# Two causal attentions worked on by pairs of heads, with probabilities scaled on GpSimd

### What is the reference?

```python
# first block, second layer (16 heads; k and v gathered at the selected keys)
logits = jnp.einsum('bqhd,bqkhd->bhqk', qb, kg).astype(f32) * att_scale
logits = jnp.where(valid, logits, -jnp.inf)
p = jax.nn.softmax(logits, axis=-1).astype(vg.dtype)
return jnp.einsum('bhqk,bqkhd->bqhd', p, vg)
...
# second block (8 heads): three dilated branches, merged by their maxima
scores = jnp.einsum('brhnqd,brhnkd->brhnqk', qb, kk) * (ATT_HEAD_DIM ** -0.5)
scores = scores + alibi[None, None, :, None]
scores = jnp.where(valid[None, None, None], scores, -jnp.inf)
m = jnp.max(scores, axis=-1)
p = jnp.exp(scores - m[..., None])
den = jnp.sum(p, axis=-1)
num = jnp.einsum('brhnqk,brhnkd->brhnqd', p, vv.astype(jnp.float32))
```

### What was edited?

- The attentions go over pairs of heads. The logits of the two heads, which lie in rows 0 to 63 and 64 to 127 of the operands, are issued in alternation, into five PSUM banks. The value products of a pair use only the head's own 64 columns and write rows 0 to 63 or 64 to 127 of one PSUM bank; they are issued in alternation too.
- The scaling of the probabilities moves from ScalarE to GpSimd, which does it between two stretches of its weight splits.
- The 20 transposes of a pair go through two PSUM banks in five pieces of 512 columns. VectorE copies pieces 0, 2 and 4 out, ScalarE pieces 1 and 3.
- The high and low parts of the output are written for a pair at once (128x512) and not for a head (64x512).
- The probabilities have six buffers and not three, the transposed ones five of 512 columns and not two of 1280.

The old bodies of the functions are shown above, so most of the removed lines are left out here.

```diff
-        BLOCKS = [3, 2, 0, 1]
         P_AT = {3: 0, 2: 4 * P, 0: 7 * P, 1: 8 * P}
-        L_AT = {3: (0, 0), 2: (1, 0), 0: (1, 3 * P), 1: (2, 0)}
-
-        T_AT = {0: (3, 0), 1: (4, 0), 3: (4, 3 * P), 2: (5, 0)}
-        PT_AT = {kb: (bank - 3) * T + c for kb, (bank, c) in T_AT.items()}
         N_P = P * TB * (TB + 1) // 2
-        PR_BUFS, PT_BUFS = 3, 2
+        PR_BUFS, PIECES = 6, 5
+
+        LOGITS = [(0, 3), (1, 3), (0, 2), (1, 2), (0, 1), (1, 0), (1, 1), (0, 0)]
+        L_AT = {(0, 3): (0, 0), (1, 3): (1, 0), (0, 2): (2, 0), (0, 0): (2, 3 * P), (1, 2): (3, 0), (1, 0): (3, 3 * P),
+                (0, 1): (4, 0), (1, 1): (4, 2 * P)}
+        MASKS = [(0, 3), (1, 3), (1, 2), (1, 0), (0, 2), (0, 0), (0, 1), (1, 1)]
+        NTH_MASK = {which: n + 1 for n, which in enumerate(MASKS)}
+        BANK_FULL = {bank: max(n + 1 for n, which in enumerate(LOGITS) if L_AT[which][0] == bank) for bank in range(5)}
+        BANK_READ = {bank: max(NTH_MASK[which] for which in LOGITS if L_AT[which][0] == bank) for bank in range(5)}
+
+        TURNED = [[(0, 0, tb) for tb in range(4)],
+                  [(0, 1, 1), (0, 1, 2), (0, 1, 3), (0, 3, 3)],
+                  [(0, 2, 2), (0, 2, 3), (1, 2, 2), (1, 2, 3)],
+                  [(1, 0, tb) for tb in range(4)],
+                  [(1, 1, 1), (1, 1, 2), (1, 1, 3), (1, 3, 3)]]
+        PT_AT = {(0, 0): (0, 0), (0, 1): (1, 0), (0, 3): (1, 3 * P), (0, 2): (2, 0), (1, 2): (2, 2 * P),
+                 (1, 0): (3, 0), (1, 1): (4, 0), (1, 3): (4, 3 * P)}
+        PV_BANK, T_BANK = 5, 6
 
...
+            def piece_out(self, j, k):
+
+                return (self.pt_act, 2 * j + k // 2 + 1) if k % 2 else (self.pt_dve, 3 * j + k // 2 + 1)
+
+            def probs(self, j, s):
+
+                return self.pr[(2 * j + s) % PR_BUFS]
 
         def attn_tensor(pe, a, banks_free=None):
 
-            def logits(h):
-                rows = slice(HD * (h % 2), HD * (h % 2 + 1))
-                for k, tb in enumerate(BLOCKS):
-                    bank, c = L_AT[tb]
-                    if h and tb != 0:
-                        pe.wait_ge(a.masked, TB * (h - 1) + {3: 1, 2: 3, 1: 4}[tb])
+            def logits(j, these):
+                for n in these:
+                    s, tb = LOGITS[n]
+                    rows = slice(HD * s, HD * (s + 1))
+                    bank, c = L_AT[s, tb]
+                    if j:
+                        pe.wait_ge(a.masked, 8 * (j - 1) + BANK_READ[bank])
+                    if (s, tb) == (1, 1):
+                        pe.wait_ge(a.L_ready, 8 * j + LOGITS.index((0, 1)) + 1)
                     keys = (tb + 1) * P
-                    last = pe.matmul(ps[:, bank, c:c + keys], a.qT[rows, h // 2, tb * P:(tb + 1) * P], a.kT[rows, h // 2, 0:keys],
...
+                    pe.matmul(ps[:, bank, c:c + keys], a.qT[rows, j, tb * P:(tb + 1) * P], a.kT[rows, j, 0:keys],
+                              start=True, stop=True).then_inc(a.L_ready, 1)
+
+            def turn(j, k):
+                n = PIECES * j + k
+                if n >= 2:
+                    pe.wait_ge(*a.piece_out((n - 2) // PIECES, (n - 2) % PIECES))
+                for m, (s, kb, tb) in enumerate(TURNED[k]):
+                    p = P_AT[tb] + kb * P
+                    last = pe.transpose(ps[:, T_BANK + n % 2, m * P:(m + 1) * P], a.probs(j, s)[:, p:p + P], ident)
+                last.then_inc(a.pT_ready, 1)
+
+            def values(j):
+
+                def product(s, kb, start, stop):
+                    k, c = PT_AT[s, kb]
+                    n, h = T - kb * P, 2 * j + s
+                    return pe.matmul(ps[HD * s:HD * (s + 1), PV_BANK, kb * P:T], a.val[:, kb, h * HD:(h + 1) * HD],
+                                     a.pt[k][:, c:c + n], start=start, stop=stop)
+
+                pe.wait_ge(*a.piece_out(j, 2))
+                pe.wait_ge(*a.piece_out(j, 3))
+                if j:
+                    pe.wait_ge(a.o_done, j)
+                for kb in (0, 2):
+                    for s in range(2):
+                        product(s, kb, kb == 0, False)
+                pe.wait_ge(*a.piece_out(j, 4))
+                for kb in (1, 3):
+                    for s in range(2):
+                        last = product(s, kb, False, kb == 3)
                 last.then_inc(a.pv_done, 1)
 
-            logits(0)
-            logits(1)
+            logits(0, range(4))
             if banks_free is not None:
                 pe.wait_ge(*banks_free)
+            logits(0, range(4, 8))
+            logits(1, range(8))
+            for j in range(a.pairs):
+                more = j + 2 < a.pairs
+                pe.wait_ge(a.scaled, TB * (2 * j + 1))
+                turn(j, 0)
+                turn(j, 1)
+                if more:
+                    logits(j + 2, (0, 1))
+                pe.wait_ge(a.scaled, TB * (2 * j + 2))
+                turn(j, 2)
+                if more:
+                    logits(j + 2, (2, 3))
+                turn(j, 3)
+                if more:
+                    logits(j + 2, (4, 5))
+                turn(j, 4)
+                if more:
+                    logits(j + 2, (6, 7))
+                values(j)
+
+        def attn_scalar(act, a):
+            def exps(j, s, blocks):
+                h = 2 * j + s
+                for tb in blocks:
+                    act.wait_ge(a.masked, 8 * j + NTH_MASK[s, tb])
+                    p, n = a.probs(j, s)[:, P_AT[tb]:P_AT[tb] + (tb + 1) * P], h * TB + tb
+                    last = act.activation(p, p, ACT.Exp, bias=a.nmax[:, n:n + 1], scale=-1.0, accum_out=a.den[:, n:n + 1])
+                return last
+
+            def turned_out(j, k):
+                if j and k == 1:
+                    act.wait_ge(a.pv_done, j)
+                n = PIECES * j + k
+                act.wait_ge(a.pT_ready, n + 1)
+                act.activation(a.pt[k][:], ps[:, T_BANK + n % 2, :], ACT.Copy).then_inc(a.pt_act, 1)
+
+            def high(j):
+                act.wait_ge(a.pv_done, j + 1)
+                act.activation(a.hi[:, j, :], ps[:, PV_BANK, :], ACT.Copy).then_inc(a.o_hi, 1)
+
+            for s in range(2):
+                exps(0, s, (3, 2, 1, 0)).then_inc(a.p_ready, 1)
+            for j in range(a.pairs):
+                more = j + 1 < a.pairs
+                if j:
+                    high(j - 1)
+                turned_out(j, 1)
+                if more:
+                    exps(j + 1, 0, (3, 2))
+                turned_out(j, 3)
+                if more:
+                    exps(j + 1, 0, (1, 0)).then_inc(a.p_ready, 1)
+                    exps(j + 1, 1, (3, 2, 1, 0)).then_inc(a.p_ready, 1)
+            high(a.pairs - 1)
+
+        def attn_gpsimd(pool, a):
+
             for h in range(a.heads):
-                turn(h)
...
+                pool.wait_ge(a.r_ready, h + 1)
+                for tb in (3, 2, 1, 0):
+                    p, n = a.pr[h % PR_BUFS][:, P_AT[tb]:P_AT[tb] + (tb + 1) * P], h * TB + tb
+                    pool.tensor_scalar(p, p, a.den[:, n:n + 1], None, ALU.mult).then_inc(a.scaled, 1)
 
         def attn_vector(dve, a):
-            def masks(h):
-
-                if h >= PR_BUFS:
-                    dve.wait_ge(a.pT_ready, 3 * (h - PR_BUFS + 1))
-                for tb in BLOCKS:
-                    bank, c = L_AT[tb]
+            def masks(j, these):
+
+                for i in these:
+                    s, tb = MASKS[i]
+                    if i < 2 and 2 * j + s >= PR_BUFS:
+                        dve.wait_ge(a.pT_ready, PIECES * (j - PR_BUFS // 2 + 1))
+                    bank, c = L_AT[s, tb]
+                    h = 2 * j + s
                     keys, n = (tb + 1) * P, h * TB + tb
-                    dve.wait_ge(a.L_ready, 3 * h + bank + 1)
-                    dve.tensor_tensor_reduce(out=a.pr[h % PR_BUFS][:, P_AT[tb]:P_AT[tb] + keys], in0=ps[:, bank, c:c + keys],
+                    dve.wait_ge(a.L_ready, 8 * j + BANK_FULL[bank])
+                    dve.tensor_tensor_reduce(out=a.probs(j, s)[:, P_AT[tb]:P_AT[tb] + keys], in0=ps[:, bank, c:c + keys],
                                              in1=a.mask(tb, h), scale=-(HD ** -0.5), scalar=3e38, op0=ALU.add, op1=ALU.min,
                                              accum_out=a.nmax[:, n:n + 1]).then_inc(a.masked, 1)
 
-            def reciprocals(h):
+            def reciprocals(j, s):
+                h = 2 * j + s
                 dve.wait_ge(a.p_ready, h + 1)
                 r = a.den[:, h * TB:(h + 1) * TB]
                 dve.reciprocal(r, r).then_inc(a.r_ready, 1)
 
-            def turned_out(h):
...
+            def turned_out(j, k):
+                if j and k == 0:
+                    dve.wait_ge(a.pv_done, j)
+                n = PIECES * j + k
+                dve.wait_ge(a.pT_ready, n + 1)
+                dve.tensor_copy(a.pt[k][:], ps[:, T_BANK + n % 2, :]).then_inc(a.pt_dve, 1)
+
+            def low(j):
+                dve.wait_ge(a.o_hi, j + 1)
```

(97 more changed lines are left out.)

### What does the profiler show before the change?

The page is one execution under the profiler, slowest core; times in us unless marked ns, Lnnn a source line. Parts: engine busy times, 40 slices in busy tenths (PEclk is TensorE's granted clock), DMA queues, the critical chain, the costliest instruction groups (busy, mean ns, idle before and its releaser), DMA issues.

```text
span 2137.5 us, 25744 instructions
## 1 busy us (share of the span) xinstructions
PE 1986.8 (93%) x8968; PEld 1613.6 (75%) x8968; DVE 914.3 (43%) x1444; ACT 886.8 (41%) x1317; POOL 845.3 (40%) x368
## 2 busy tenths in 40 slices
PE   2667999999999998899999999989999999999997
PEld 1667778888888677567888888866787787888886
DVE  7898222222103689864522220067457523222103
ACT  3445444444214443475544441143535525444211
POOL 7663534444443343101444444423432134444441
PEclk7657999999999999899999999999999999999998
DMA  2000422223332222101233323222321022323321
GB/s 90 18 11 21 174 87 89 98 89 102 104 94 81 87 79 73 46 1 34 85 99 98 98 98 98 98 75 80 131 76 40 30 80 97 98 89 101 104 94 44
DMA packets 51665, 170.71 MB, mean 80 GB/s; under 512 B 6672, under 2 KB 11536, under 8 KB 50960
## 3 DMA queue, kind: packets, MB, share of 16 engines
q1 hardware_dynamic: 50448, 166.59, 23.8%
q10 hardware_dynamic: 1152, 3.26, 0.5%
HBM read 165.37 MB, written 2.10 MB: 78 GB/s over the span
## 4 chain that ended last, share of the span: by engine, by line
PE 77%; DVE 13%; DVEq 5%; ACT 2%; issue 1%; ACTq 0%; DMA 0%; SPq 0%
PE ps L228 21%; PE ps L229 21%; PE ps L230 21%; PE ps L1103 3%; PE ps L1127 3%; PE ps L1308 1%; PE ps L1117 1%; PE ps L1310 1%; PE ps L1309 1%; DVE score L1551 1%; DVEq L615 1%; DVE convT L1930 1%; DVE h_lo L1048 1%; DVE top L1547 1%; DVE rope_a L1486 1%
## 5 line engine op out<-in xcount | busy, mean ns | idle before, releaser
L218 POOL TENSOR_TENSOR w_lo<-raw,w_hi 128x1024 fp32r<-128x1024 f32 x296 | 717.5, 2432 | 1189.6 <-ACT w_hi L211 1189.6
L228 PE MATMUL ps<-h_hi,w_hi 128*128 128x512 f32 (+1 forms) x1456 | 573.2, 394 | 8.6 <-DVE h_lo L1048 4.5
L230 PE MATMUL ps<-h_hi,w_lo 128*128 128x512 f32 (+1 forms) x1456 | 569.1, 391 | 0.0
L229 PE MATMUL ps<-h_lo,w_hi 128*128 128x512 f32 (+1 forms) x1456 | 568.9, 391 | 0.0
L211 ACT ACTIVATE w_hi<-raw 128x1024 fp32r<-128x1024 f32 x296 | 311.7, 1057 | 503.0 <-PE ps L230 440.8
L228 PEld LDWEIGHTS ps<-h_hi,w_hi 128*128 128x128 f32 (+1 forms) x1456 | 273.8, 188 | 68.9 <-issue 9.1
L230 PEld LDWEIGHTS ps<-h_hi,w_lo 128*128 128x128 f32 (+1 forms) x1456 | 273.6, 188 | 58.9
L229 PEld LDWEIGHTS ps<-h_lo,w_hi 128*128 128x128 f32 (+1 forms) x1456 | 273.9, 188 | 58.3 <-issue 0.5
L228 PE MATMUL ps<-hid_hi,w_hi 128*128 (+1 forms) x528 | 205.4, 389 | 0.0
L229 PE MATMUL ps<-hid_lo,w_hi 128*128 (+1 forms) x528 | 205.4, 389 | 0.0
L230 PE MATMUL ps<-hid_hi,w_lo 128*128 (+1 forms) x528 | 205.4, 389 | 0.0
(11 more groups left out here) (359 smaller groups left out, 2471.4 us busy)
## 6 DMA issues: line engine op xcount, KB each, us to landing
raw<-in_w_gu SPq DMA_DIRECT2D x132, 512.0 KB, 3.4
raw<-in_w_down SPq DMA_DIRECT2D x66, 512.0 KB, 3.5
raw<-in_w_mix SPq DMA_DIRECT2D x33, 512.0 KB, 3.5
raw<-in_w_dsa SPq DMA_DIRECT2D x29, 512.0 KB, 3.4
raw<-in_w_glu SPq DMA_DIRECT2D x16, 512.0 KB, 3.8
raw<-in_w_out SPq DMA_DIRECT2D x12, 512.0 KB, 3.4
raw<-in_w_o SPq DMA_DIRECT2D x8, 512.0 KB, 3.4
s_x<-in_xs SPq DMA_DIRECT2D x1, 2048.0 KB, 9.5
```

Of the source, the lines that this page charges most:

```text
L218: pool.tensor_tensor(w_lo[slot][:], raw[slot][:], w_hi[slot][:].bitcast(F32), ALU.subtract)\
L228: pe.matmul(o, wh, ah, start=start, stop=False)
L229: pe.matmul(o, wh, al, start=False, stop=False)
L230: return pe.matmul(o, wl, ah, start=False, stop=stop)
```

### How fast was the old version?

| what | us |
|---|---|
| median of 3 runs (lowest, highest) | 2149.13 (2139.37, 2150.74) |
| the profiled execution, its own time | 2139.34 |
| its span | 2137.5 |
| TensorE busy | 1986.8 (93%) |
| VectorE busy | 914.3 (43%) |
| ScalarE busy | 886.8 (41%) |
| GpSimd busy | 845.3 (40%) |

### What happened to the run time?

Slower: a run takes 0.76% more time than it did.

The changed kernel takes 2164.53 us (median of 10 runs, 2155.51 to 2168.57) where the kernel before takes 2149.24 us (median of 10, 2139.37 to 2152.6). The ratio is 1.0076 with a 95% interval of 1.0056 to 1.0096: slower by 15 us. The forecast was 2119 us.

What follows compares the result with a forecast made beforehand. TensorE was taken to bound the attentions before, at 11.6 us for two heads; pairs were to take 8.5. Saving 3.1 on 8 and 4 pairs gives 37 us, less 4 per start about 29: 2119 us, range 2098 to 2150.

Steps and rivals of the forecast that it cites:

- save 37 us: Both attentions: 3.1 us saved on each of 8 and 4 pairs, 37 us before the longer starts.
- TensorE sets the pace before, 11.6 us for two heads: Attentions of the kernel before: TensorE never idle over 83 us, a head every 5.80 us, two heads 11.6.
- If the halves work side by side, logits and values of a pair take 2.4 to 2.6 us each: TensorE in a pair: array halves overlap, logits and values about 2.4 to 2.6 us each; given seven in ten.
- The sum of 7.1 us a pair: TensorE's time for a pair if halves overlap: logits and values 2.4 to 2.6 us each, 20 transposes 2.2.
- GpSimd takes about 3 us a head, by its weight splits: Scaling on GpSimd: 1280 columns take about 3 us, 6.1 a pair, judged from 2.4 us for 1024 columns.
- The scaling stands in a loop near 8 us; I take 8.5 us a pair: Steady pairs: GpSimd's scaling loops with the second head's reciprocal, transposes, copies and masks, near 8 us; 8.5 taken.
- Starting costs 4 us each time: Start of each attention: twelve masks, a reciprocal and a GpSimd scaling precede the first transposes, 4 us more each.
- A less dense TensorE may have its clock lowered, 2 us or so: Attentions: a less dense TensorE may have its clock lowered for longer, which could take 2 us or so.
- The rival named as strongest: Attentions: halves don't overlap, a pair stays at 11.6 us, kernel about 2155 us; overlap itself was given seven in ten.

### Why the kernel got slower, and why the forecast was wrong

**The main cause.** The change contains a gain and a larger loss. Working on pairs by halves of the array gains: with the scaling left on ScalarE, the pairs take 2125.15 us against 2148.59 of the kernel before (ratio 0.9892). The move of the scaling to GpSimd turns this into 2164.53 us against 2149.24. GpSimd needs 8.50 us for the two heads of a pair, and the order of the other engines puts a round of 3.7 to 5.6 us behind it before the next pair can begin: transposes of pieces 2 and 3 (a piece is 512 columns of a pair's transposed probabilities, of five), ScalarE's copy, the rest of the exponentials, the reciprocal. In series this is 12.2 to 14.1 us a pair in the first attention, where two heads took 11.6 before. Reordering the exponentials and reciprocals alone, with the same work on the same engines and the start as long as before the reordering, brought a pair to 9.91 us and the kernel to 2133.48. Leaving out most of the scaling brought it to 8.25 and 2101.00.

Against the kernel before, the two attentions grew by 21.9 us: 10.6 in their starts, 8.5 in their pairs and 2.8 at their ends. The pairs' part is that small because the kernel before also ran its first two heads of the first attention at the low clock (6.88 and 11.31 us, where a head takes 5.80), 6.6 us in all. Against the forecast it is the pairs that count: they were to save 37 us and cost 8.5.

| us | one head at a time | pairs and halves |
|---|---|---|
| scaled on ScalarE | 2149 (before) | 2125 |
| scaled on GpSimd | 2158 | 2165 (the change) |

The two parts don't add. The move costs 9 to 12 us with one head at a time (by which of the two sets of runs of the kernel before is taken), where the steady period stayed at 5.80 us, and 39 us with pairs.

**"TensorE sets the pace before, 11.6 us for two heads."** Right; it was never idle in the 83 us read.

**"If the halves work side by side, logits and values of a pair take 2.4 to 2.6 us each."** Right in kind. Values of two heads took 2.37 us where one head had taken 2.42; logits products of 1792 columns took 1.77 us where 3.3 would be needed in turn. The Trainium skill, page "TensorE: Matmul & The Clock Gate", Part 3, says that products in different tiles of the array run concurrently, and these rows agree. The sum of 7.1 us a pair was too low: with the scaling mostly left out TensorE was without a gap at 8.25. The logits were mis-sized most: all eight products of a pair took 3.16 us, where 2.4 to 2.6 were taken. The transposes took 2.78 and not 2.2, the values 2.31.

**"GpSimd takes about 3 us a head, by its weight splits."** Mis-sized: 4.25 us. The rate was near (2.5 ns a column, 2.4 in the splits), but each instruction has a fixed part, and four instructions of 128 to 512 columns pay it four times. Its forms, in the changed kernel (busy us, mean ns | idle before):

```profile
L1226 POOL TENSOR_SCALAR pr<-pr,den 128x512 f32<-128x512 f32 x16 | 25.0, 1563 | 48.4 <-DVE den L1247 48.4
L1226 POOL TENSOR_SCALAR pr<-pr,den 128x384 f32<-128x384 f32 x16 | 19.9, 1242 | 0.0
L1226 POOL TENSOR_SCALAR pr<-pr,den 128x256 f32<-128x256 f32 x16 | 14.8, 923 | 0.0
L1226 POOL TENSOR_SCALAR pr<-pr,den 128x128 f32<-128x128 f32 x16 | 9.6, 603 | 0.0
```

From 128 to 512 columns the time grows by 960 ns for 384 columns, 2.5 ns each, which leaves 0.28 us fixed. The Trainium skill, page "GPSIMD Engine Reference", section 4.1 "Engine selection", lists one-input elementwise work on GpSimd as roughly line-rate. These rows don't agree: VectorE copied 512 columns (from PSUM) in 0.69 us, ScalarE scaled them in 0.72 and GpSimd in 1.56.

**"The scaling stands in a loop near 8 us; I take 8.5 us a pair."** This is the step that failed. The loop was drawn through the second head's scaling alone, as if GpSimd could scale the next pair's first head meanwhile. It could not, as the last two of that head's exponentials stood behind ScalarE's copy of this pair's piece 3, and its reciprocal behind them and behind VectorE's copy of piece 2. With both scalings in the loop it is 8.50 + 3.96 = 12.46 us at the full clock, 4 us more than taken, and the sign of the result with it. The mis-sized scaling alone would have left the 8.5 us as they were, since two heads take 8.50; only in series does it add, 2.4 us a pair. At the forecast's 3.05 us a head the same loop would be 10.1 us, an estimate from its 6.1 us and the gap of 3.96.

**"Starting costs 4 us each time."** Nearly right: 5.3 us in each attention, of which the longer scaling of the first head (4.25 against 1.92 us) would explain 2.3. Pairs with the scaling left on ScalarE had starts 4.5 and 2.9 us longer than the kernel before, so more than half of it comes with the pairs themselves.

**"A less dense TensorE may have its clock lowered, 2 us or so."** Too small, and left out of the sum: 37 less 8 are the 29 us of gain forecast. In the first attention the gap of GpSimd was 3.96 us where TensorE had the full clock and 5.3 to 5.6 where it was low for part of it. Four of the seven periods were of the second kind, which makes 6.2 us. It is not the cause alone: at the full clock the period is still 12.46, longer than 11.6. With one head at a time and the scaling on GpSimd, the second attention stayed at the low clock for 20 us where it was 0.87 and 1.00 before, and grew by 10.5 us, 2.4 of them the start. The first attention of the same run had its full clock back sooner than before and was 1.3 us shorter, so the length of the start doesn't settle the clock; what does isn't shown.

**The rival named as strongest** (the halves don't overlap) was not what happened, and its time of 2155 us lay near the result by chance.

### What carries over to other kernels?

When work moves to an idle engine, don't compare its busy time with the period; follow the order of every engine from the end of that work to its next beginning, with all of its work for one period in the loop. If the input of the next period stands in some engine's program behind a use of this period's output, the times add, and the cure is to issue the next period's input first. Price many short instructions by their fixed part too. Read the granted clock stretch by stretch in both kernels: here the kernel before had slow stretches as well, and one of them hid 6.6 us of the loss.

### What did the runs show of the hardware?

- GpSimd's multiplication by a per-partition factor in fp32 took 0.28 us plus 2.5 ns a column (603 ns for 128, 1563 for 512). ScalarE did the four blocks of a head in 1.92 us, GpSimd in 4.25.
- Adjacent fp32 products on the two column halves into one PSUM bank took 2.37 us for two heads' values, where one head had taken 2.42. On the two row halves into different banks, the first four logits products took 1.77 us where about 3.3 would be needed in turn, but all eight of a pair took 3.16 where two heads had taken about 4.7.
- With one pause of 1.30 us a pair (scaling on ScalarE) TensorE had the full clock from 910 to 940 us. With two pauses a pair, one of 1.83 to 1.98 us and one of 0.64 to 2.08 (the changed kernel), the mean granted clock of the windows from 920 to 980 us was 0.67 to 0.91.
